# The last two chunks of a prompt projection exchanged: output gates fifth, GLA values sixth

## The diff under test

Columns of output gates (`GG0`) become the fifth chunk, columns of GLA values (`GV0`) the sixth. The places in scratch stay as they were. What was tied to the last chunk by name (the hand-over of the first two tiles to attention, the end of the tables on VectorE) is tied to the values now. GpSimd's `make_tables` is called at the sixth tile of the fourth chunk, and the closing stores are two instead of three, as a tile of values is stored one step earlier than a tile of gates.

```diff
-QKV, CMP_SLC, WIN_GATE, GLA_QK, GLA_V, GLA_G = range(6)
-CHUNKS = [[(0, BANK)], [(KV0, BANK)], [(KV0 + BANK, 256 + 3 * HEADS), (GA0, RANK)], [(GQ0, BANK)], [(GV0, BANK)],
-          [(GG0, BANK)]]
+QKV, CMP_SLC, WIN_GATE, GLA_QK, GLA_G, GLA_V = range(6)
+CHUNKS = [[(0, BANK)], [(KV0, BANK)], [(KV0 + BANK, 256 + 3 * HEADS), (GA0, RANK)], [(GQ0, BANK)], [(GG0, BANK)],
+          [(GV0, BANK)]]
...
-                    at = (c - GLA_QK) * BANK
+                    at = {GLA_QK: 0, GLA_V: BANK, GLA_G: 2 * BANK}[c]
...
-                ring.wait_filled(sp, "main", GLA_G * TILES - 1)
+                ring.wait_filled(sp, "main", GLA_V * TILES - 1)
...
-                        place_, GLA_G * TILES + i + 1, Y_PLACES)))
+                        place_, GLA_V * TILES + i + 1, Y_PLACES)))
...
-                if m - 3 >= GLA_G * TILES and m - 3 < GLA_G * TILES + 2:
-                    hand_over(m - 3 - GLA_G * TILES)
+                if m - 3 >= GLA_V * TILES and m - 3 < GLA_V * TILES + 2:
+                    hand_over(m - 3 - GLA_V * TILES)
             last = len(STEPS)
-            for m in (last - 3, last - 2, last - 1):
+            for m in (last - 2, last - 1):
                 store(m)
...
-                if (c, i) == (GLA_V, 0):
+                if (c, i) == (GLA_QK, 5):
                     make_tables(nc, pool, tables, tables_step)
...
-                if (c, i) == (GLA_G, 0):
+                if (c, i) == (GLA_V, 0):
                     finish_tables(nc, dve, tables, tables_step, dve_tables)
```

## What the kernel has to compute

```python
h = rms_norm(x, ln_mix)
q, kv, gate, gq, gk, gv, gg, ga = jnp.split(h @ w_in, SPLIT_POINTS, axis=-1)
...
o_g, s_new = gla_recurrence(gq, gk, gv, log_a, gla_s0.astype(jnp.float32))
o_g = rms_norm(o_g, gla_norm) * jax.nn.silu(gg.reshape(B, T, GLA_HEADS, GLA_DV).astype(jnp.float32))
...
x = x + jnp.concatenate([o_nsa.astype(x.dtype), o_g], axis=-1) @ w_out
```

## Baseline

| | |
|---|---|
| time, median of 3 runs | 1982.28 us (1981.8 to 1986.55) |
| the profiled execution: its time, its span | 1984.33 us, 1982.6 us |
| mean granted clock of TensorE | 0.951 |
| TensorE matmuls (PE), weight loads (PEld) busy | 1805.0 us (91%), 1580.9 us (80%) |
| VectorE (DVE), ScalarE (ACT), GpSimd (POOL) busy | 992.9, 635.4, 462.2 us |
| stretch 245 to 294 us (GLA values): PE busy, granted clock | 49.00 of 49.00 us, 1.00 |
| stretch 294 to 343.3 us (output gates): PE busy, granted clock | 49.24 of 49.30 us, 1.00 |
| stretch 343.3 to 356.7 us: PE busy, granted clock | 0.00 of 13.40 us, 0.57 |
| copies of a finished tile to `y` (L677), median | 0.688 us |
| GpSimd's wait ahead of its silu multiplication (L531) | 110.6 us in 8 waits, longest 84.4 us |

### Profiler output for the unedited kernel

How to read it: one execution, slowest core, us unless ns; L and a number is a source line. 1 busy time by engine, 2 the same in 40 slices (tenths; PEclk the granted TensorE clock), 3 DMA queues, 4 the chain that set the end, 5 groups by cost and what they waited for, 6 DMA issues and landing times. The chain is left out here.

```text
span 1982.6 us, 32744 instructions
## 1 busy us (share of the span) xinstructions
PE 1805.0 (91%) x12023; PEld 1580.9 (80%) x12023; DVE 992.9 (50%) x1934; ACT 635.4 (32%) x1373; POOL 462.2 (23%) x438
## 2 busy tenths in 40 slices
PE   5999999799999858878769879999999999899998
PEld 4878787688888734545448679999999999899998
DVE  4746116488788624444335444454445444443543
ACT  3524222366666412333222111111111111444543
POOL 1322103212111142222101012111111110544543
PEclk8999999699999969999869989999999999899999
DMA  4325223123220078888804211121111110221220
GB/s 158 117 95 161 82 92 117 57 83 127 87 76 12 25 248 256 286 305 270 260 21 156 75 48 43 51 54 43 42 42 42 42 42 29 81 75 58 74 74 22
DMA packets 158312, 199.78 MB, mean 101 GB/s; under 512 B 15921, under 2 KB 104130, under 8 KB 158082
## 3 DMA queue, kind: packets, MB, share of 16 engines
q1 hardware_dynamic: 146578, 178.82, 28.1%
q10 hardware_dynamic: 8736, 10.55, 1.7%
q0 software_dynamic: 2896, 9.05, 1.4%
HBM read 163.25 MB, written 39.27 MB: 102 GB/s over the span
## 5 line engine op out<-in xcount | busy, mean ns | idle before, releaser
L2903 PE MATMUL up_bank<-normed_lo,gate_up_hi 128*128 128x384 f32 (+1 forms) x1056 | 346.1, 328 | 7.2 <-DVE gate_up_lo L2945 7.2
L2905 PE MATMUL up_bank<-normed_hi,gate_up_lo 128*128 128x384 f32 (+1 forms) x1056 | 345.8, 328 | 0.0
L2904 PE MATMUL up_bank<-normed_hi,gate_up_hi 128*128 128x384 f32 (+1 forms) x1056 | 345.8, 327 | 0.0
L2903 PEld LDWEIGHTS up_bank<-normed_lo,gate_up_hi 128*128 128x128 f32 x1056 | 198.6, 188 | 7.4 <-DVE gate_up_lo L2945 7.4
L2904 PEld LDWEIGHTS up_bank<-normed_hi,gate_up_hi 128*128 128x128 f32 x1056 | 198.6, 188 | 0.0
L2905 PEld LDWEIGHTS up_bank<-normed_hi,gate_up_lo 128*128 128x128 f32 x1056 | 198.6, 188 | 0.0
L3114 DVE TENSOR_TENSOR normed_lo<-hidden,normed_hi 128x1088 fp32r<-128x1088 f32 x89 | 116.5, 1316 | 151.5 <-ACT normed_hi L3048 151.4
L3095 PE MATMUL down_bank<-normed_lo,normed_hi 128*128 128x384 f32 x528 | 174.1, 330 | 8.8 <-POOL normed_lo L3080 8.6
L2939 POOL TENSOR_TENSOR gate_up_lo<-gate_up_raw,gate_up_hi 128x2048 fp32r<-128x2048 f32 x20 | 92.2, 4610 | 380.6 <-ACT gate_up_hi L2912 380.6
L3080 POOL TENSOR_TENSOR normed_lo<-down_raw,normed_hi 128x256 fp32r<-128x256 f32 x88 | 136.1, 1551 | 184.1 <-ACT normed_hi L3056 184.1
L2917 ACT ACTIVATE silu<-up_bank 128x384 f32<-128x384 f32 (+1 forms) x66 | 31.4, 475 | 451.0 <-PE up_bank L2905 451.0
(11 more groups left out here) (356 smaller groups left out, 3355.4 us busy)
## 6 DMA issues: line engine op xcount, KB each, us to landing
pages<-in_cache_nsa_kv SPq DMA_DIRECT2D x256, 256.0 KB, 4.2
gate_up_raw<-in_w_gate SPq DMA_DIRECT2D x22, 512.0 KB, 4.0
gate_up_raw<-in_w_up SPq DMA_DIRECT2D x22, 512.0 KB, 5.3
down_raw<-in_w_down SPq DMA_DIRECT2D x8, 1408.0 KB, 5.9
w_in_raw<-in_w_in SPq DMA_DIRECT2D x20, 512.0 KB, 5.4
gla_in<-gla_in_rows SPq DMA_DIRECT2D x8, 896.0 KB, 4.5
gla_in_rows<-y SPq DMA_DIRECT2D x24, 256.0 KB, 2.0
x_in<-in_x_prompt SPq DMA_DIRECT2D x8, 512.0 KB, 4.6
```

The costliest lines, as they stand in the source:

```text
L2903: nc.tensor.matmul(out, w_hi, x_lo, start=(k == 0), stop=False)
L2904: nc.tensor.matmul(out, w_hi, x_hi, start=False, stop=False)
L2905: last = nc.tensor.matmul(out, w_lo, x_hi, start=False, stop=(k == KT - 1))
```

## Timing with the edit

The kernel now needs 0.51% less time.

The changed kernel took 1972.22 us (median of 15 runs, 1963.92 to 1979.82), the old one 1982.28 us (15 runs, 1976.48 to 1989.68). The ratio is 0.9949, with a 95% interval from 0.9934 to 0.9964: 10.1 us off, between 7.1 and 13.1. The profiled execution of the new kernel took 1975.01 us with a span of 1973.3 us.

The account below looks back on a forecast made before the run. TensorE was taken to bound the kernel only up to the projection's last tile, then to wait about 13.5 us on the silu's tail; 8.8 us off gave 1973.5 us, 8 times in 10 between 1968 and 1977.5.

Parts of the forecast that it names:

- the tail of the silu: Behind the projection's last matmul: one turn takes 6.42 us against 5.44 us per tile, last store issued at 352.86 us.
- Removing the tail: End of projection: a 0.7 us copy, store at about 344.1 us, attention at 348.0 instead of 356.8, gaining 8.8 us.
- The splits of the last weights: Fifth chunk, VectorE: splits of 0.75 us each fit into a 2.13 us wait per turn, with no price on TensorE.
- The slack ahead of TensorE's first use of the last split: Sixth chunk's first tile: last split at about 295.7 us, TensorE needs it at about 299; slack 3.3 us.
- The chain of the silu: Moved into the fifth chunk, it was to end near 305 us, far ahead of 343.
- GpSimd's building of tables: Moves one step earlier, to where GpSimd stood idle 84.4 us; no price on TensorE expected.
- The clock: Attention's first 23 us at 0.51 granted clock: fall expected to remain, its end moving some us either way; left open.

## Afterwards

### Why the prediction held in its sum, and which of its steps missed

The prediction was 1973.5 us (1968 to 1977.5) and faster; the kernel took 1972.22 us in place of 1982.28. Six more runs in another series gave 1967.80 us, just under that range: the sum holds the idle time of TensorE, and what came on top of it was not in it.

**The main cause is the tail of the silu behind the projection's last matmul.** In the old order the output gates came last, and each of their tiles passes through ScalarE, VectorE and GpSimd with one buffer between them, one turn of 6.42 us for tiles that TensorE delivers every 5.44 us. The backlog and the last tile's own way kept the last store back to 352.86 us, while TensorE was done at 343.2 and idle for 13.53 us. With the values last TensorE is idle for 4.71 us: 8.8 us less. When three reciprocals were put ahead of the last store of the new order, the idle time was 13.52 us again, and the time on two chips was 1980.89 and 1982.67 us, 3.2 us and 2.6 us under the old kernel's with intervals that include no difference; nothing but the tail had been put back. When the old order was given two buffers, so that a tile no longer waits for the one just before it, the idle time fell to 6.92 us and the time by 7.1 us (3.6 to 10.9).

**Removing the tail: 8.8 us of idle time predicted, 8.8 measured.** Its two terms, from the last store's issue to attention (3.9 us) and the copy ahead of that store (0.7 us), are in the new trace with 3.90 and 0.68 us.

**The splits of the last weights fit in without a price: this step missed by a size.** The prediction put them into VectorE's wait of 2.13 us in each turn and left the turn at 6.42 us. They do fit, but they run beside GpSimd's multiplication, which then takes 1.64 us in place of 1.29, and the turn becomes 6.75 us. The Trainium skill, SBUF — State Buffer, section "Who interferes with whom", says that a VectorE instruction with two inputs in SBUF contends with a GpSimd instruction that reads SBUF; the split has two such inputs, and the 0.35 us of this trace agree. The slack ahead of TensorE's first use of the last split was 1.7 us, not the 3.3 us of the prediction. TensorE came to it at 297.67 us instead of about 299, in a trace that ran 1.1 us ahead as a whole, and with the longer turns the split was no earlier for that (it ended at 295.93 us, with 295.7 forecast). TensorE did not wait, so the time did not change.

**The chain of the silu ends near 305 us, far ahead of the projection's end: held.** Its last multiplication starts at 303.56 us and takes 1.29. The prediction saw GpSimd's building of tables move into an idle time of 84.4 us. In fact the tables were ready before that idle time, at 220.7 us in the old trace, and they are ready at 219.5 us in the new one, 35 us before the first silu tile: the 1.1 us between the two are the lead of the whole trace.

**The clock: left out of the sum, and it was not nothing.** The prediction expected attention's start at half rate to remain and its end to move by some us. In the old trace attention's first 27.30 us had a granted clock of 0.58, and the same work took 23.30 us at 0.79 in the new one; all of attention took 320.5 and 314.1 us. But this is not simply the shorter idle time: with the long tail put back attention took 315.1 and 317.8 us, and with the array kept busy through the old order's idle time, where attention's first 23.50 us had a clock of 0.78, the kernel still took 1981.73 us, 0.6 us under the old one (4.6 under to 3.4 over). So most of the gain did not come through the clock of attention's start; TensorE's earlier start is what gave it. The Trainium skill, TensorE: Matmul & The Clock Gate, Part 1, tells of two rates, half and full, with no third between on one core; in stretches of 2 us around attention's start the traces here show 0.50 and 1.00, and other values only where the clock rose or fell.

**What stays open.** The new order was 10.1 us (7.1 to 13.1) under the old one in 15 runs and 18.0 us (14.1 to 21.8) in 6 runs of another series; the idle time is 8.8 of these. If there is more to it than these, it went with the tail as well: the new order with the long tail took 14.9 us more than without it on the same chip (12 runs of 1971.8 to 1990.58 us against 6 of 1964.35 to 1971.78), and nothing else differed. Resampling these few runs puts the difference between 8 and 18 us in 95 of 100 draws, so the idle time may still be all of it. The means of the runs' granted clocks point to where the rest may be:

| kernel | runs | mean granted clock | time at half rate |
|---|---|---|---|
| old order, two chips | 23, 23 | 0.953, 0.954 | 185, 182 us |
| new order, two series | 15, 6 | 0.959, 0.962 | 163, 149 us |
| new order, busy idle time | 6 | 0.961 | 155 us |
| new order with long tail, two chips | 12, 12 | 0.956, 0.955 | 174, 177 us |
| old order, busy idle time | 12 | 0.956 | 173 us |
| old order, two buffers | 12 | 0.957 | 171 us |

(Time at half rate is worked out as 2 x (1 - clock) x span.) About 11 us of the old order's half rate lie in its idle time itself (13.4 us at 0.57) and end no work later. Beyond these the new order has some 10 to 20 us fewer at half rate, over the whole kernel. The traces show one place of it. Attention, from its first matmul to the store of its state, took 314.1 to 314.5 us in the four traces whose last store of the projection is issued by 345 us (the new order three times, one of them with the busy array, and the old order with two buffers), and 315.1 to 320.5 us in the four with that store at 351.8 us or later. The old order with the busy array is one of the latter (315.8 us), so it isn't idle TensorE alone. How an earlier start shortens attention by some us stays open; one profile of each run, whose stages differ by up to 7 us from trace to trace, can't settle it.

### What to carry to other kernels

A stage that ends in a barrier should end in its cheapest work: what counts is not how busy an engine is on average but what still has to run behind the bottleneck's last instruction. A chain over several engines with one buffer between them falls behind if its turn (6.42 us) is longer than the bottleneck's (5.44 us), and the sum of the arrears is paid at the barrier; put the chain earlier, where arrears cost nothing, or give it a second buffer, which took away 6.6 of the 8.8 us of idle time here. Look in the timeline for the stretch before each stage's first matmul in which the bottleneck is idle, and follow its last store back.

### What the runs showed of the hardware that was not expected

Attention ran at half rate within its first 2 us in every trace in which the array had been idle before it for 4.7 to 13.5 us; where the array was kept busy to 1.2 and 1.4 us before it, the clock was at 1.00 at first and fell to 0.50 all the same, about 7 us and 2 us later. The full rate came back at quite different times with the same work waiting: in the old trace the clock was still at 0.50 in its first 20 us, while in the new one the first 23.30 us had a mean of 0.79. Full busy time did not bring it back at once: the stretch from 370 to 376 us of the old trace shows TensorE busy for 6.00 of 6.00 us at 0.50.

```profile
362.00:370.00 8.00, 7.29 (x33) 6.93 (x32) 3.97 (x24) 5.10 (x20) 2.10 (x3) 0.50 0.00 0
370.00:376.00 6.00, 6.00 (x30) 4.91 (x30) 3.53 (x21) 2.79 (x15) 0.00 (x0) 0.50 0.00 0
376.00:380.00 4.00, 4.00 (x22) 3.47 (x20) 1.98 (x7) 1.83 (x8) 0.00 (x0) 0.57 0.00 0
```

And a high clock at a stage's start can be worth nothing at its end: about 1.3 us gained in attention's first 22 us with the array kept busy were gone when the state was stored, 314.1 us after the start in both traces.

Part of the long turn is two engines side by side. In the old order VectorE's addition of one took 0.43 us in the first turn, while GpSimd was idle, and 0.90 us in the next six, where it starts while GpSimd's second multiplication runs. These 0.47 us are in the turn of 6.42 us; without them it would be an estimated 5.95 us, still longer than the 5.44 us of a tile of matmuls.

```profile
301.11 0.43 DVE L899 TENSOR_SCALAR gained<-gained 128x512 f32<-128x512 f32 x1 [14.79 <-ACT gained L690]
...
306.38 1.30 POOL L534 TENSOR_TENSOR y<-y,gla_gain 128x512 f32<-128x512 f32 x1
...
307.06 0.90 DVE L899 TENSOR_SCALAR gained<-gained 128x512 f32<-128x512 f32 x1 [2.13 <-ACT gained L690]
```
